# Hybrid decoder layer: queries split into two parts in the projection stage and stored as two parts; later load of head 1's two-part keys; the new token's state driven in mid-block

**Profile.** The page is one execution under the profiler, slowest core; times in us unless marked ns, Lnnn a source line. Parts: engine busy times, 40 slices in busy tenths (PEclk is TensorE's granted clock), DMA queues, the critical chain, the costliest instruction groups (busy, mean ns, idle before and its releaser), DMA issues. The chain is left out here.

```text
span 1165.7 us, 14569 instructions; the slowest of 8 cores (1132.5 to 1165.7 us)
## 1 busy us (share of the span) xinstructions
PE 1023.2 (88%) x5526; PEld 737.2 (63%) x5542; DVE 604.5 (52%) x1004; ACT 322.4 (28%) x611; POOL 147.1 (13%) x265
## 2 busy tenths in 40 slices
PE   5298899999999999999889943999999999884897
PEld 4277778888787879787567821455454454443684
DVE  6134827364564646474587343456466463378413
ACT  5113133031313131323331105333333333315101
POOL 2040600000000000000000030113232231005000
PEclk9597978888899999999899955999899898775687
DMA  6424415344252626263333499273564600390111
GB/s 181 87 80 123 65 43 137 56 124 80 84 128 84 120 93 119 93 148 137 110 77 87 50 134 210 71 151 81 119 121 97 133 28 5 86 276 32 37 55 55
DMA packets 127680, 116.42 MB, mean 100 GB/s; under 512 B 82950, under 2 KB 98800, under 8 KB 125426
## 3 DMA queue, kind: packets, MB, share of 16 engines
q1 hardware_dynamic: 122218, 93.43, 34.2%
q0 software_dynamic: 4352, 22.05, 9.1%
q10 hardware_dynamic: 1040, 0.00, 0.0%
HBM read 82.43 MB, written 33.02 MB: 99 GB/s over the span
## 5 line engine op out<-in xcount | busy, mean ns | idle before, releaser
L1178 PE MATMUL banks<-x_hi,w_hi 128*128 128x512 f32 x488 | 201.7, 413 | 16.9 <-DVE u_stage L930 5.3
L1178 PE MATMUL banks<-x_hi,w_lo 128*128 128x512 f32 x488 | 199.2, 408 | 0.0
L1178 PE MATMUL banks<-x_lo,w_hi 128*128 128x512 f32 x488 | 199.2, 408 | 0.0
L1178 PE MATMUL banks<-w_hi,x_hi 128*128 128x390 f32 x256 | 101.2, 395 | 48.7 <-ACT v_stage L1062 24.1
L1474 ACT ACTIVATE probs<-banks,negc 128x512 f32<-128x512 f32 (+7 forms) x192 | 92.0, 480 | 180.4 <-PE banks L1525 180.3
L1538 PE MATMUL banks<-probs,v_tok 128*64 128x512 f32 (+30 forms) x384 | 134.7, 434 | 1.6 <-issue 1.6
L1178 PEld LDWEIGHTS banks<-x_hi,w_hi 128*128 128x128 f32 x488 | 96.7, 198 | 43.5 <-issue 16.8
L1391 DVE TENSOR_REDUCE part_max<-banks 128x1 f32<-128x512 f32 x120 | 80.6, 688 | 65.0 <-PE banks L1498 30.5
L1178 PEld LDWEIGHTS banks<-x_hi,w_lo 128*128 128x128 f32 x488 | 96.6, 198 | 22.2
L1178 PEld LDWEIGHTS banks<-x_lo,w_hi 128*128 128x128 f32 x488 | 96.9, 199 | 20.4
L1523 PEld LDWEIGHTS banks<-qhi,k_hi_lo 128*128 128x128 f32 x192 | 37.0, 192 | 96.6 <-ACT probs L1474 51.6
(11 more groups left out here) (381 smaller groups left out, 1497.9 us busy)
## 6 DMA issues: line engine op xcount, KB each, us to landing
x_raw<-in_x_t SPq DMA_DIRECT2D x72, 256.0 KB, 4.7
w_lo_raw<-in_w_in SPq DMA_DIRECT2D x5, 1536.0 KB, 7.8
out_v_all<-v_stage SPq DMA_DIRECT2D x32, 192.0 KB, 4.0
u_ft<-u_stage SPq DMA_DIRECT2D x24, 256.0 KB, 2.0
khi_t<-k_split SPq DMA_DIRECT2D x24, 256.0 KB, 2.1
klo_t<-k_split SPq DMA_DIRECT2D x24, 256.0 KB, 2.4
u_chunks<-u_ft SPq DMA_DIRECT2D x64, 96.0 KB
k_hi_lo<-khi_t POOLq DMA_DIRECT2D x12, 512.0 KB, 7.1
```

Of the source, the lines that this page charges most:

```text
L1178: mm = pe.matmul(dst, lhsT, rhs, start=(k == 0 and ws is whi and xs is xhi), stop=(k == KD - 1 and ws is wlo))
```

**Old kernel.**

| what | before |
|---|---|
| median of 3 runs | 1164.91 us (1164.67 to 1185.64) |
| the profiled execution's span, slowest core (core 0) | 1165.7 us |
| the other cores' spans | 1132.5 to 1162.8 us |
| TensorE busy | 1023.2 us (88%) |
| VectorE busy | 604.5 us (52%) |
| ScalarE busy | 322.4 us (28%) |
| GpSimd busy | 147.1 us (13%) |
| 590 to 610 us: TensorE, VectorE busy | 17.84, 16.80 us of 20; granted clock 1.00 |
| 630 to 640 us: TensorE, VectorE busy | 9.60, 9.86 us of 10; granted clock 1.00 |
| 670 to 690 us: TensorE busy | 2.56 us of 20; granted clock 0.56, then 0.50 |
| 690 to 720 us: TensorE busy | 15.83 us of 30; granted clock 0.50 |
| 690 to 720 us: moved by the DMA engines | 223, 233, 212 GB/s in each 10 us |
| TensorE waiting in 560 to 760 us, longest | 16.6 us for the split of head 0's queries, 16.1 us for that of the others |

**Task.**

```python
z = einsum('bld,de->ble', rmsnorm(x, g_norm), w_in)
q, k, v, f, gate_a, u, gate_s, q_m, gate_m = split(z, cuts)      # 6 FoX heads of 64
c = cumsum(log_sigmoid(f + b_f))
s = einsum('bqhd,bkhd->bhqk', q, k) * HEAD_DIM ** -0.5 + c_q - c_k
fox = softmax(where(causal, s, -inf)) @ v * silu(gate_a)
# S5: h = lam_bar * h + b_bar u;  y = Re(C h) + d_skip * u, also for one new token a core
# memory attention over 256 tokens, then y = rmsnorm(x + concat(...) @ w_out)
# 4096 prompt tokens, D_MODEL 1024, all in float32
```

**Change tried.** The three strips of queries of the ninth block are scaled, split and stored as those of the keys are (ScalarE writes the high part, VectorE the low one, and both share the keys' staging tiles); attention loads both parts straight to their places: the high part three times (twice into `qhi`, once into `qone`) and the low part once. Constant rows of zeros and ones come from DRAM too (`edge_rows`, stored in the projection stage). The splits in `fox` go. SyncE issues the loads of heads 1 to 5 after the values of head 0. The two-part keys of head 1 are loaded by GpSimd's queue inside head 0's loop; the high-part copy for the first pass stays at the start. In the ninth block the new token's drive and state come after strips 9 and 10 instead of after the last one, and ScalarE copies the row factors before strip 0 instead of strip 1.

```diff
@@ -663,7 +666,7 @@
     seen = {}
     staged = []
     for b, si, m in outs:
-        kind = "k" if SEGS[si][0] == "k" else "v" if SEGS[si][0] == "v" else "u" if SEGS[si][0] == "u" else "o"
+        kind = "k" if SEGS[si][0] in ("k", "q") else "v" if SEGS[si][0] == "v" else "u" if SEGS[si][0] == "u" else "o"
         staged.append(seen.setdefault(kind, 0))
         seen[kind] += 1
     x_v = a["x_t"].rearrange("(k p) (b t) -> b k p t", p=P, t=TB)
@@ -775,13 +778,19 @@
                     sp.dma_start(o["k_own"][r, NCB * b:NCB * (b + 1)], kown[:]).then_inc(kown_stored, 16)
                     sp.wait_ge(klo_done, i + 1)
                     sp.dma_start(c.klo_t[r, TB * b:TB * (b + 1)], khl[:, 1].bitcast(F32)).then_inc(k_stored, 16)
+                elif name == "q":
+                    r = slice(m * P, (m + 1) * P)
+                    sp.wait_ge(khi_done, i + 1)
+                    sp.dma_start(c.qhi_t[r], khl[:, 0].bitcast(F32)).then_inc(k_stored, 16)
+                    sp.wait_ge(klo_done, i + 1)
+                    sp.dma_start(c.qlo_t[r], khl[:, 1].bitcast(F32)).then_inc(k_stored, 16)
                 else:
                     if name in GATES:
                         sp.wait_ge(gated, sum(1 for x in outs[first[NTB]:n + 1] if SEGS[x[1]][0] in GATES))
                         dst = c.gate_t[GATES[name] + m * P:GATES[name] + (m + 1) * P]
                     else:
                         sp.wait_ge(dve_took, taken_dve[n])
-                        dst = (c.q_t if name == "q" else c.qm_t)[m * P:(m + 1) * P]
+                        dst = c.qm_t[m * P:(m + 1) * P]
                     sp.dma_start(dst, ost[:, i % 2]).then_inc(o_stored[i % 2], 16)
 
             def store_z(si):
...
@@ -929,12 +938,15 @@
                         dve.wait_ge(uown_done, i)
                     dve.tensor_tensor(ust[:], bank[:].rearrange("p (n t) -> p t n", t=STEP), rbc[:].rearrange("p (n t) -> p t n", t=STEP), M_
                                       ).then_inc(dve_took, 1)
-                elif name == "k":
+                elif name in ("k", "q"):
                     if i:
                         dve.wait_ge(khi_done, i)
-                        dve.wait_ge(kown_done, i)
+                        dve.wait_ge(kown_done, min(i, 3 * NTB))
                         dve.wait_ge(klo_done, i)
-                    dve.tensor_tensor(kraw[:], bank[:], rbc[:], M_).then_inc(dve_took, 1)
+                    if name == "k":
+                        dve.tensor_tensor(kraw[:], bank[:], rbc[:], M_).then_inc(dve_took, 1)
+                    else:
+                        dve.scalar_tensor_tensor(kraw[:], bank[:], HD ** -0.5, rbc[:], M_, M_).then_inc(dve_took, 1)
                     dve.wait_ge(khi_done, i + 1)
                     dve.tensor_tensor(khl[:, 1], kraw[:], khl[:, 0].bitcast(F32), S_).then_inc(klo_done, 1)
                 else:
@@ -1033,13 +1045,14 @@
                         gates.decays(dve)
                     if b == NTB and i == 10:
                         gates.copy_rows(dve)
+                    if b == NTB and i == 10:
+                        s5.sample_state(dve)
                     if b == NTB and i == 11:
                         s5.skip(dve, NTB - 1, y_own)
                     if b >= NTB - 1 and n == seg_last[si]:
                         take_z(si)
                     if n in split_after:
                         low_w(dve, split_after[n])
-            s5.sample_state(dve)
             s5.sample_skip(dve, ys)
 
         @block.scalar
...
@@ -1097,7 +1112,7 @@
                 for n in range(first[b], first[b + 1]):
                     _, si, m = outs[n]
                     i = n - first[b]
-                    if i == 1:
+                    if i == (1 if b < NTB else 0):
                         rows(b)
                     if b + 1 < NB and is_last[n]:
                         for n2 in range(KD * (b + 1), KD * (b + 2)):
@@ -1201,6 +1216,7 @@
                     gates.cumulate(pe)
                 if b == NTB and i == 9:
                     gates.turn(pe)
+                    s5.sample_drive(pe)
                 if b >= LAG and i == 5:
                     s5.read_out(pe, b - LAG)
                 if b == NTB and i == 11:
@@ -1208,7 +1224,6 @@
                     s5.read_out(pe, NTB - 1)
                 if b >= NTB - 1 and n == seg_last[si]:
                     new_token(si)
-            s5.sample_drive(pe)
             s5.sample_read(pe)
 
 
...
@@ -1300,15 +1315,21 @@
                 for r in range(2):
                     sp.dma_start(m_v[h, r], og[HD * r:HD * (r + 1), h % 2]).then_inc(o_stored[h % 2], 16)
 
-            for part, hs in enumerate((slice(0, 1), slice(1, NF))):
+            def load_q(part, hs):
+                edge = c.edge_rows.rearrange("o (h t) -> o h t", h=NF)[:, hs]
+                sp.dma_start(qone[0:HD, hs].bitcast(F32), q_v[0][:, hs]).then_inc(q_in[part], 16)
+                sp.dma_start(qone[HD:HD + 2, hs].bitcast(F32), edge).then_inc(q_in[part], 16)
                 for r in range(2):
-                    sp.dma_start(q2[HD * r:HD * (r + 1), hs], q_v[:, hs]).then_inc(q_in[part], 16)
-                if part == 0:
-                    load_decay(0)
+                    sp.dma_start(qhi[HD * r:HD * (r + 1), hs].bitcast(F32), q_v[0][:, hs]).then_inc(q_in[part], 16)
+                sp.dma_start(qlo[0:HD, hs].bitcast(F32), q_v[1][:, hs]).then_inc(q_in[part], 16)
+                sp.dma_start(qlo[HD + 1:HD + 2, hs].bitcast(F32), edge[0:1]).then_inc(q_in[part], 16)
+
+            load_q(0, slice(0, 1))
+            load_decay(0)
             load_values(0)
-            for h in range(1, 2):
-                load_decay(h)
-                load_values(h)
+            load_decay(1)
+            load_q(1, slice(1, NF))
+            load_values(1)
             mx.load_unit(nc, sp, a, c)
             for h in range(NF):
                 if h + 2 < NF:
@@ -1333,6 +1354,9 @@
 
             def add_head(h):
                 for kb in POOL_TILES:
+                    if h == 0 and kb == POOL_TILES[1]:
+                        for qd in (0, 2):
+                            load_keys(1, qd, 2, first=False)
                     n, q0 = NT * h + kb, q_from(kb)
                     pool.wait_ge(ex, n + 1)
                     if kb == POOL_TILES[0]:
@@ -1353,7 +1377,7 @@
                 load_keys(0, qd, 1, scored=False)
             for h in range(2):
                 for qd in (0, 2):
-                    load_keys(h, qd, 2, first=h > 0)
+                    load_keys(h, qd, 2, first=h > 0, scored=h == 0)
                 if h == 0:
                     pool.memset(acc_pool[:, :, 0:q_from(POOL_TILES[0])], 0.0).then_inc(ones_set, 1)
                     pool.wait_ge(ones_set, 1)
@@ -1367,23 +1391,6 @@
 
         @block.vector
         def _(dve):
-            def split_q():
-
-                dve.memset(qone[HD:HD + 2, 0].bitcast(F32), 1.0).then_inc(q_ready, 1)
-                dve.wait_ge(q_ready, 1)
-                dve.memset(qone[HD:HD + 1, 0].bitcast(F32), 0.0).then_inc(q_ready, 1)
-                dve.wait_ge(q_in[0], 32)
-                dve.tensor_copy(qhi[:, 0], q2[:, 0]).then_inc(q_ready, 1)
-                dve.wait_ge(q_ready, 3)
-                dve.memset(qlo[HD:HD + 2, 0].bitcast(F32), 0.0).then_inc(q_ready, 1)
-                dve.tensor_copy(qone[0:HD, 0], qhi[0:HD, 0].bitcast(F32)).then_inc(q_ready, 1)
-                dve.tensor_tensor(qlo[0:HD, 0], q2[0:HD, 0], qhi[0:HD, 0].bitcast(F32), S_).then_inc(q_ready, 1)
-
-            def low_q():
-                dve.wait_ge(q_high, 1)
-                dve.tensor_tensor(qlo[0:HD, 1:], q2[0:HD, 1:], qhi[0:HD, 1:].bitcast(F32), S_).then_inc(q_low, 1)
-                dve.wait_ge(rows_set, 3)
-
             def maxima(h, n0, n1, banks):
                 for n in range(n0, n1):
                     r, ch = pre[n]
...
@@ -1449,16 +1454,6 @@
 
         @block.scalar
         def _(act):
-            act.wait_ge(q_in[1], 32)
-            act.activation(qhi[:, 1:], q2[:, 1:], ACT.Copy).then_inc(q_high, 1)
-            act.wait_ge(q_high, 1)
-            act.activation(qone[0:HD, 1:], qhi[0:HD, 1:].bitcast(F32), ACT.Copy).then_inc(q_high, 1)
-
-            for n, (rows, value) in enumerate(((qone[HD:HD + 2, 1:], 1.0), (qone[HD:HD + 1, 1:], 0.0), (qlo[HD:HD + 2, 1:], 0.0))):
-                r = rows.shape[0]
-                act.activation(rows, c.ones[HD:HD + r, 0:1].unsqueeze(2).to_broadcast([r, NF - 1, OWN]), ACT.Copy, scale=value
-                               ).then_inc(rows_set, 1)
-                act.wait_ge(rows_set, n + 1)
             for h in range(NF):
                 for kb in range(NT):
                     n = NT * h + kb
@@ -1555,16 +1550,14 @@
                         mm = pe.matmul(c.bank[5][rows, t0:t0 + HQ], w, x[:, half], start=start, stop=stop, skip_group_check=True)
                 mm.then_inc(folded, 1)
 
-            pe.wait_ge(q_ready, 6)
+            pe.wait_ge(q_in[0], 96)
```

(29 more changed lines are left out.)

**Estimate beforehand.** VectorE's order of work in the last projection block and attention's wait for queries were taken to set the time. Barrier costs of 5.5 us less 2 us gained in attention: 1164.9 + 5.5 - 2 = 1168.4 us, range 1157 to 1175.

**Effect.** Change in run time: +1.2%.

| | before | after |
|---|---|---|
| median of the slowest core | 1165.66 us (4 runs) | 1179.93 us (4 runs, 1174.94 to 1182.85) |
| ratio after to before (fast runs) | | 1.0121, 95% interval 1.0076 to 1.0166 |
| the profiled execution, slowest core | 1165.7 us | 1176.9 us |
| mean of the eight cores' spans there | 1151.7 us | 1156.7 us |
| TensorE busy | 1023.2 us | 1006.1 us |

The kernel became slower by about 14 us, or 1.2%. The forecast was 1168 us, a loss of 3.

The account below looks back on a forecast made before the run.

Parts of the forecast that it names:

- the removed split: Behind the barrier, TensorE waits 16.18 us for ScalarE's split of heads 1 to 5; dropping it was to save 11.8 us.
- The stores: End of the ninth block: the log forget gates' store, moved back 3.1 us, and those behind it hold the barrier.
- the query strips: Ninth block: second subtraction and wait for ScalarE delay query 2 by 2.8 us, perhaps 1.4 at the next bank; counted 3.5.
- The drive: Ninth block: the new token's drive, 1.57 us for each of two parts, moves ahead of the last two strips; 3.1 us.
- The gain at the tail: End of the projection stage: taking the new token's drive off the tail gives back about 1 us.
- Attention: Behind the barrier: queries land at 721 to 723 instead of 723.69, gaining 1.5 us, plus 0.5 for the early table; 2 us.
- The 0.5 us more for ScalarE's table: Attention start: loading the ACT table early was to gain 0.5 us more.
- The strongest way to the other side: Attention: queue unblocks sooner, queries land near 712, whole split saved, barrier moves only 3 us; then 1157 us.

**Why the prediction was wrong.**

**The main cause of the 14 us.** The ninth projection block takes 94.3 us instead of 82.3, on all eight cores. With the two-part queries alone it took 90.0 us, with the drive of the new token's state in mid-block alone 86.9 us, so the queries' split costs 7.7 us and the drive 4.6 us there. Behind the barrier the second tile of scores, where heads 1 to 5 are first needed, comes at 46.8 us instead of 43.8. From the start of the block to the output product this makes 13.4 us on the mean of the cores. The mean of the cores' whole spans grew by only 5.0 us, as the start and the output product were shorter; the 14 us are a difference of slowest cores, and in the profiled pair (core 0) 5.2 of its 11.2 us were lost at the start, where the change does nothing that a trace shows. No variant's whole time was steady enough to show the block's loss in it; the causes here are shown stage by stage.

**What held.** The prediction had the kernel lose at the barrier by VectorE's order of work in the ninth block, and that the queries' loads, issued behind the values on a queue that blocks, would eat most of what the removed split gives. Both are what the traces show. The stores did hold the barrier: it opened 17.3 us behind the issue of the log forget gates' store, 20.5 before. TensorE did wait before its fifth strip for a query strip that VectorE took behind the long recurrence, and the queries of heads 1 to 5 were issued only when the queue came free. The sizes were off.

**The step that failed first: the query strips were booked with 3.5 us.** (Its own parts, 2.8 us for the third query strip and up to 1.4 at the next bank, add up to 4.2.) Measured are 7.7 us. Two things were missing in the term.

- The staging tile is one. The price of a strip was taken from the keys, one subtraction of 0.69 us and 0.70 us of waiting for ScalarE. But the first two query strips are both ready when the row factors are, 0.8 us apart once the split is in, while key strips come a strip of matmuls apart. On core 0 ScalarE could not write the second high part before the first strip's store had landed, and waited 3.62 us for it; VectorE stood 2.72 us instead of 0.70. The wait before the fifth strip became 6.70 us in place of the 1.52 + 2.8 reckoned.
- TensorE's clock was left out. Standing 6.7 us, it was granted 0.50 (1.2 GHz) for 6.8 or 10.2 us on every core, where the kernel before ran the whole block at 1.00 (2.4 GHz). What of that time lies behind the wait runs at half speed: on core 0 the wait ended at 610.6 and the fall at 614 us. With the split alone, one core waited 7.3 us instead of 1.6 and then ran 5.5 us at half speed, which is worth about 2.7 us (an estimate: half of the 5.5). With a later wait of 0.6 us that fell away this adds up to 7.8 us; its block grew by 7.5. With the low parts subtracted on GpSimd and the strips staged in two tiles, the wait was 1.7 to 2.6 us, the fall 3.4 us on seven cores, and the block 87.7 us instead of 94.3.

**The drive was booked with 3.1 us and cost 4.6.** Its matmuls take the 3.1 us that was booked for them (1.57 us for each of two parts before the change). On seven of eight cores a fall of the grant to 0.50 for 3.4 us follows; the one core without it took 3.1 us exactly. The gain at the tail was put at 1 us and measured as 0.8 (1.2 with the drive alone). So the barrier moved by 11.2 us where 5.5 were booked.

**Attention was booked with a gain of 2 us; it lost 3.0 up to the second tile and 1.8 up to head 1.** The 1.8 us are small because one core before (core 2) was granted 0.50 until 68.8 us behind the barrier, the other seven until 48 to 53; without it the loss up to head 1 is 2.9 us. The wait was put at 38 us from the first issue by the bytes that must land, 8.1 MB at 210 GB/s, so 721 to 723 us by the clock of the kernel before (the 223, 233 and 212 GB/s that the profile before shows there are 223 on the mean and would make it 36 us). The 0.5 us more for ScalarE's table, loaded at 694.79 instead of 723.66 us on core 0, cannot be seen beside TensorE's 12.86 us of waiting for the queries. That term treated the queue as if the queries flowed in as soon as there was room. In fact nothing of them was issued in the 24 us in which the queue stood blocked behind the values, and they then needed 17.7 us of their own (724.4 to 742.1): the second tile came 47.3 us behind the barrier on that core. With the same loads issued ahead of the values it came at 38.3 us on the mean, near the 39 to 41 us behind the barrier that the bytes gave, though the values then came behind. Neither half is enough: with the queries ahead but head 1's 2 MB of two-part keys loaded at the start again, it came at 47.3 us. The Trainium skill, "DMA: Bandwidth & Descriptors", Issuing engines are not separate DMA queues, says that transfers issued by different engines run on the same 16 DMA engines and interleave; that agrees with these two runs, in which GpSimd's keys delay SyncE's queries.

**The first pass came 7.8 us later and it did not matter.** The prediction had no term for the first matmul of attention. It came at 15.9 us behind the barrier instead of 8.1, because it waits for all six query loads of head 0, though it reads two, and for a decay row issued behind them. With that row ahead it came at 14.7 us, and with a wait for the two query loads alone at 6.5 us, and the second tile not earlier than before (37.8 against 38.3 us): it was off the path.

**The strongest way to the other side did not come.** It wanted the queue to unblock sooner. It did, after 24.33 us instead of 37.67, since 2 MB of keys were away, but the 2.56 MB of queries were only issued then.

**What stays open.** The output product and the end took 5.2 us less than before on the mean. TensorE was granted 1.00 for most of the output product on six cores after and on none before, where all eight had 0.81. This may belong to the change: in the five profiled executions with the two-part queries, 34 of 40 cores had 1.00 there and did the output product in 45 to 47 us; in the two without them, the kernel before and the one with the drive alone, 2 of 16 did, and the others took 50 to 53 us. If it does, the change's net loss is nearer 8 us than 13.4. The cores of one execution are not independent and no run parts the two, so it is not shown; nor is it known why the grant differs there.

The 13 us that core 0 lost in its first weights' wait: two cores had it after, two with the low parts on GpSimd, six with only attention's loads reordered, none before, with the split alone, with the drive alone or with the first pass waiting for two loads. On core 0 SyncE issued the second of these loads of weights at 37.60 us instead of 31.62, as the small loads ahead of it in its queue took longer to issue, and it landed 22.6 us behind its issue instead of 15.5. Why is open.

**To carry to other kernels.**

A unit of work moved onto an engine costs what it does at the place where it is put, not its mean elsewhere: look at what comes ready at the same moment, how many staging tiles there are, and which long chain stands behind it. When a wait of TensorE grows from 1.5 to 6 us, book the matmuls behind it at half clock as well. A load that is made larger must not be issued behind one that blocks the queue; compare the landing by bytes with the time of its issue, and take the later.

**What the runs showed of the hardware that was not expected.**

- The grant fell behind matmuls and not only in waits: with the drive alone, 96 matmuls of one column each (3.1 us) ran in mid-block with no wait around them, and on seven of eight cores the grant was 0.50 for the 3.4 us that followed; the block took 1.5 us more there than on the core without a fall.
- The falls had few lengths, 3.4, 6.8 and 10.2 us. Behind TensorE's wait before the fifth strip of the ninth block there was none on the eight cores where it had been 1.5 or 1.6 us, nor on one with 1.7; it was 3.4 us on seven cores with a wait of 1.9 to 2.6 us, and 6.8 or 10.2 us on all cores with 6.6 to 7.6 us. So a wait of 1.9 us or more cost more than its own length here.
- In three runs some cores were granted 0.81 for 44 to 75 us, from 3 to 8 us behind such a fall: six cores with the split alone, where the block took 96 us instead of 90, four with the reordered loads, where it took 100 to 102 instead of 94 to 97, and two when the first pass waited for two loads only. The Trainium skill, "TensorE: Matmul & The Clock Gate", Seeing it yourself, tells of a peak-current limiter that takes a whole die to 13/16 of the clock once three of its cores run dense matmuls. The level agrees (0.81); the whole die does not: with the split alone cores 4 and 5 were at 0.81 and cores 6 and 7 of the same die at 1.00.
